# Hybrid attention and convolution block: the shift and gate rows of the conditioning vector on TensorE alone, in four 32-column strips

### What does this kernel compute?

```python
def reference(x, c, w_ada, b_ada, g_pre, w_in, w_dw, b_dw, g_cnorm, b_cnorm, w_pw2, b_pw2, w_out, g_post):
    c_act = jax.nn.silu(c)                       # (1, 1024)
    mod = c_act @ w_ada + b_ada                  # (1, 3072)
    shift, scale, gate = jnp.split(mod, 3, axis=-1)
    h = rmsnorm(x, g_pre) * (1.0 + scale) + shift
    q, k, v, g_att, q_i, k_i, w_i, u_glu, g_conv = jnp.split(h @ w_in, SPLIT_POINTS, axis=-1)
    # each query attends to the 256 keys with the highest indexer score
    y_att = dsa_sparse_attention(q, k, v, q_i, k_i, w_i) * jax.nn.silu(g_att)
    y_conv = conformer_conv(u_glu, ...) * jax.nn.silu(g_conv)    # glu, 31 taps, layernorm, swish, matrix
    y = jnp.concatenate([y_att, y_conv], axis=-1) @ w_out
    return x + gate * rmsnorm(y, g_post)
```

### Which lines change?

The shift row's eight chunks all go to TensorE, as products with 32 columns of weights, of which column 0 holds the chunk of `c_act` and the others hold zeros. Chunk k writes the 32 PSUM partitions from 32 * (k % 4), so each half takes eight products into four strips, two into each. The product that turns the row into columns sums the strips, as it now contracts over 128 partitions. The gate row's products are of the same kind, sixteen of them, put where TensorE waits for the convolution's sum; ScalarE copies the four partial rows, and the product with ones that was there before sums them. VectorE's two shift partials, ScalarE's eight gate products and GpSimd's seven gate additions are gone. The gate weights are loaded whole, into the place of `scale_w`/`ag_w`, once the last product with `ag_w` is done. The search is as before.

```diff
...
@@ -90,13 +88,13 @@
         r1 = region(32 * K)
         scale_w = at("scale_w", r1, [P, KC, KC, P])
         ag_w = at("ag_w", r1, [P, 2 * CC, KC, P])
+        gate_w = at("gate_w", r1, [P, KC, D])
         sc = at("sc", r1, [P, NH, T])
 
         r2 = region(32 * K)
         xt = at("xt", r2, [P, KC, T])
         q_w = at("q_w", r2, [P, CC, KC, P])
         ga_w = at("ga_w", r2 + 16 * K, [P, KC, HALF])
-        gate_w = at("gate_w", r2, [P, GATE_SLOTS - 2, D])
         brow = at("brow", r2, [P, D])
         xres = at("xres", r2 + 16 * K, [P, D])
         og = at("og", r2 + 20 * K, [P, D])
...
@@ -164,14 +161,14 @@
         kk = new("kk", [P, T])
         xs = new("xs", [P, T])
         xsb = new("xsb", [P, T])
-        shift_part = at("shift_part", place[0] - 4 * K, [P, 2, HALF])
         ndm = new("ndm", [P, T])
         nd = new("nd", [P, T], F16)
         v = new("v", [P, TB, HD])
         shp = new("shp", [P, T])
-        srow = at("srow", place[0] - 4 * K, [1, T])
+        srow = at("srow", place[0] - 4 * K, [P, T])
         q = new("q", [P, NH, P], F32R)
         parts = new("parts", [P, 2, 2, P])
+        c_pad = at("c_pad", place[0] - 2 * K, [P, KC, 32])
         vrow = at("value_row", r5 + 4 * K, [1, HD])
         ones = new("ones", [P, P])
         small = new("small", [P, 128])
...
@@ -336,8 +333,7 @@
         GROUPS = (range(0, 4), range(4, 6), range(6, 8))
         O_BANK = [4, 4, 4, 4, 7, 7, 4, 4]
 
-        SHIFT_DVE = (range(0, 4), range(2, 6))
-        SHIFT_PE = [[k for k in range(KC) if k not in SHIFT_DVE[n]] for n in range(2)]
+        GATE_PART = (2, 4)
 
         def shift_landed(half, k):
             return s_shift_w[2 * half + k // HC + (half == 1 and k >= 6)]
@@ -355,11 +351,6 @@
         assert pool_steps[-1][0]
 
         diagonals = [(c, DVE_TAPS + n) for c in range(CC) for n in range(PE_TAPS)]
-
-        def gate_slot(k):
-
-            n = k % GATE_SLOTS
-            return gate_w0[:, n, :] if n < 2 else gate_w[:, n - 2, :]
 
         def two(bank, n=T):
 
@@ -400,24 +391,18 @@
             load(q_w[:], w_q, s_qw)
             sp.wait_ge(s_srow, 2)
             load(gc_w[:], w_gc, s_gcw)
-            sp.wait_ge(s_lg, NI)
-            for k in range(2):
-                load(gate_slot(k), w_gate[k], s_gw[k])
             load(ga_w[:], w_ga, s_gaw)
+            load(pw2_w[:], w_pw2, s_pw2w)
+            load(gpost[:], g_post, s_post)
+            sp.wait_ge(s_agp, 2 * CC)
+            for k in range(KC):
+                load(gate_w[:, k, :], w_gate[k], s_gw[k])
             sp.wait_ge(s_qp, 1)
-            for k in range(2, GATE_SLOTS):
-                load(gate_slot(k), w_gate[k], s_gw[k])
-            for k in range(GATE_SLOTS, KC):
-                sp.wait_ge(s_gadd, max(1, k - GATE_SLOTS))
-                load(gate_slot(k), w_gate[k], s_gw[k % GATE_SLOTS])
+            load(brow[:], b_gate, s_post)
             sp.wait_ge(s_dgu, 1)
             load(wo[:, CC:KC, :], w_out[:, CC:KC, :], s_wo[1])
-            load(pw2_w[:], w_pw2, s_pw2w)
-            load(gpost[:], g_post, s_post)
             sp.wait_ge(s_sc, 2 * NH)
-            sp.wait_ge(s_gadd, KC - 1)
             load(wo[:, 0:CC, :], w_out[:, 0:CC, :], s_wo[0])
-            load(brow[:], b_gate, s_post)
             sp.wait_ge(s_gap, 1)
             load(xres[:], x_res, s_xres)
             for j in range(2):
@@ -457,12 +442,26 @@
 
             def shift_row(half):
 
-                sums = [(shift_landed(half, k), 16, c_act[:, k:k + 1], shift_w[:, half, k, :]) for k in SHIFT_PE[half]]
-                sums.insert(4 * half, (s_spart, half + 1, ones[:, 0:1], shift_part[:, half, :]))
-                for n, (ready, count, one, other) in enumerate(sums):
-                    pe.wait_ge(ready, count)
-                    ins = nc.tensor.matmul(psum[0:1, BANK_OWN, :], one, other, start=(n == 0), stop=(n == len(sums) - 1))
+                if half == 0:
+                    pe.wait_ge(s_cpad, 1)
+                for k in range(KC):
+                    strip = 32 * (k % 4)
+                    pe.wait_ge(shift_landed(half, k), 16)
+                    ins = nc.tensor.matmul(psum[strip:strip + 32, BANK_OWN, :], c_pad[:, k, :], shift_w[:, half, k, :],
+                                           start=(k < 4), stop=(k >= 4))
                 ins.then_inc(s_srow, 1)
+
+            def gate_partials():
+
+                pe.wait_ge(s_relu, NI)
+                pe.wait_ge(s_u, CC)
+                for k in range(KC):
+                    strip = 32 * (k % 4)
+                    pe.wait_ge(s_gw[k], 16)
+                    for a in range(2):
+                        ins = nc.tensor.matmul(psum[strip:strip + 32, GATE_PART[a], :], c_pad[:, k, :],
+                                               gate_w[:, k, halves(a)], start=(k < 4), stop=(k >= 4))
+                ins.then_inc(s_gpart, 1)
 
             def shift_columns(half):
 
@@ -472,7 +471,7 @@
                     pe.wait_ge(s_shift, 1)
                 for k in range(HC * half, HC * half + HC):
                     last = nc.tensor.matmul(psum[:, BANK_COL, SHR + k:SHR + k + 1], srow[:, k * P:(k + 1) * P],
-                                            ones[0:1, 0:1], start=True, stop=True)
+                                            ones[:, 0:1], start=True, stop=True)
                 last.then_inc(s_shr, 1)
 
             def key_bias(half):
@@ -655,6 +654,7 @@
 
             for n in range(CC):
                 if n == CC - 1:
+                    gate_partials()
                     conv_mean()
                 own_product(BANK_GC, gc_w, n, s_gcp)
 
@@ -671,6 +671,8 @@
             for n in range(2 * NH):
                 if n >= 4:
                     pe.wait_ge(s_sce, n - 3)
+                if n == 2:
+                    pe.wait_ge(s_gkept, 2)
                 bank = SCORE_BANK[n % 4]
                 nc.tensor.matmul(psum[:, bank, :], q[:, n // 2, :], k_hi[:, halves(n % 2)], start=True, stop=False)
                 nc.tensor.matmul(psum[:, bank, :], q[:, n // 2, :], k_lo[:, halves(n % 2)], start=False, stop=True)\
@@ -697,7 +699,7 @@
 
             def gate_rows(a):
 
-                pe.wait_ge(s_gadd, KC - 1)
+                pe.wait_ge(s_gkept, 2)
                 if a == 0:
                     pe.wait_ge(s_gas, 1)
                 else:
@@ -818,7 +820,7 @@
                                      scale=rstd[:, b:b + 1]).then_inc(s_kvs, 1)
             for half in range(2):
                 act.wait_ge(s_srow, half + 1)
-                nc.scalar.copy(srow[:, halves(half)], psum[0:1, BANK_OWN, :]).then_inc(s_srs, 1)
+                nc.scalar.copy(srow[:, halves(half)], psum[:, BANK_OWN, :]).then_inc(s_srs, 1)
                 if half == 1:
                     make_diagonals(13, DIAGS_ACT)
                 act.wait_ge(s_shift, half + 1)
@@ -859,13 +861,6 @@
                                                    scale=col("w_dw", TAPS * (2 * pair + c) + k))
                     ins.then_inc(s_prod, 1)
                 conv_steps[0] += n
-
-            def gate_product(k):
-                act.wait_ge(s_gw[k % GATE_SLOTS], 16 * (k // GATE_SLOTS + 1))
-                if k == 0:
-                    act.wait_ge(s_srow, 2)
-                nc.scalar.activation(gate_slot(k) if k else gate_bc[:], gate_slot(k), ACT.Copy, scale=c_act[:, k:k + 1])\
-                    .then_inc(s_gprod, 1)
 
 
             act.wait_ge(s_kk, 2)
@@ -897,9 +892,6 @@
             nc.scalar.copy(vrow[:], psum[0:1, BANK_ROW, 0:HD]).then_inc(s_kept, 1)
             products(len(act_steps) - conv_steps[0])
 
-            for k in range(3):
-                gate_product(k)
-
 
 
             def keep_value_bias():
@@ -941,11 +933,11 @@
                                          bias=col("b_pw2", n)).then_inc(s_pwb, 1)
 
             keep_value_bias()
-            gate_product(3)
+            act.wait_ge(s_gpart, 1)
+            for a in range(2):
+                nc.scalar.copy(gate_bc[:, halves(a)], psum[:, GATE_PART[a], :]).then_inc(s_gkept, 1)
             keep_mean()
-            gate_product(4)
             square()
-            gate_product(5)
             keep_variance()
             diagonal()
             keep_rstd()
@@ -960,8 +952,6 @@
                         swish(c)
                 if n == BIAS_AFTER:
                     pointwise_bias()
-                if n in GATE_AFTER:
-                    gate_product(GATE_SLOTS + GATE_AFTER.index(n))
                 if n == SIGN_AFTER:
 
                     act.wait_ge(s_theta, 1)
@@ -1070,30 +1060,17 @@
                 link(V.tensor_scalar(tmp, tmp, -0.5, 1.5, ALU.mult, ALU.add))
                 link(V.tensor_tensor(dst, dst, tmp, ALU.mult))
 
-            def shift_partial(half):
-
-                for k in SHIFT_DVE[half]:
-                    dve.wait_ge(shift_landed(half, k), 16)
-                    dst, w, c = shift_part[:, half, :], shift_w[:, half, k, :], c_act[:, k:k + 1]
-                    if k == SHIFT_DVE[half][0]:
```

(39 more changed lines are left out.)

### What did one profiled run look like?

How to read it: one execution, slowest core, us unless ns; L and a number is a source line. 1 busy time by engine, 2 the same in 40 slices (tenths; PEclk the granted TensorE clock), 3 DMA queues, 4 the chain that set the end, 5 groups by cost and what they waited for, 6 DMA issues and landing times.

```text
span 212.8 us, 2877 instructions; the slowest of 8 cores (208.9 to 212.8 us)
## 1 busy us (share of the span) xinstructions
PE 160.2 (75%) x978; PEld 131.7 (62%) x978; DVE 165.6 (78%) x348; ACT 101.5 (48%) x212; POOL 90.3 (42%) x94
## 2 busy tenths in 40 slices
PE   0279787899999999999990009999990079899970
PEld 0278776771489899999980009659630058797830
DVE  1838989789353499999999999999999957984123
ACT  2043342486651594963995004595338056373130
POOL 0004565411388147894986004699406404500001
PEclk9999999997999999999998555999998558999998
DMA  5999999999999989105601995000000394000002
GB/s 143 303 323 313 332 325 344 329 313 323 323 337 348 336 301 339 63 5 189 208 0 30 398 279 180 2 0 3 2 0 0 102 370 120 3 0 0 3 0 99
DMA packets 7070, 37.70 MB, mean 177 GB/s; under 512 B 784, under 2 KB 912, under 8 KB 5264
## 3 DMA queue, kind: packets, MB, share of 16 engines
q1 hardware_dynamic: 7056, 37.52, 54.3%
HBM read 36.99 MB, written 0.52 MB: 176 GB/s over the span
## 4 chain that ended last, share of the span: by engine, by line
DVE 53%; PE 25%; DMA 10%; issue 4%; SPq 4%; ACT 2%; DVEq 0%; POOLq 0%; POOL 0%; ACTq 0%
DVE tie L1230 19%; DMA scale_w<-w_scale 10%; DVE yc L1172 6%; PE psum L464 5%; PE psum L731 4%; SPq L376 4%; PE psum L716 3%; PE psum L752 3%; DVE small L1244 3%; DVE small L1246 3%; DVE pr L1294 2%; DVE parts L1053 2%; PE psum L494 2%; DVE xsb L1277 2%; DVE parts L1050 1%
## 5 line engine op out<-in xcount | busy, mean ns | idle before, releaser
L442 PE MATMUL psum<-kvp,xt 128*128 128x192 f32 x128 | 24.4, 349 | 1.4 <-DMA xt<-x_t 1.4
L1359 POOL TENSOR_TENSOR sqacc<-sqacc,sq 128x1024 f32<-128x1024 f32 x6 | 14.2, 2374 | 26.3 <-ACT sq L797 26.3
L442 PEld LDWEIGHTS psum<-kvp,xt 128*128 128x128 f32 x128 | 22.5, 205 | 1.5 <-issue 1.5
L858 ACT ACTIVATE prod<-u,colt 128x128 f32<-128x128 f32 x60 | 18.9, 389 | 8.8 <-DVE u L1181 8.0
L1414 POOL TENSOR_TENSOR yp<-yp,prod 128x256 f32<-128x256 f32 x30 | 21.9, 729 | 2.3
L1393 POOL TENSOR_TENSOR gate_bc<-gate_bc,gate_w 128x1024 f32<-128x1024 f32 x7 | 17.8, 2537 | 9.6 <-ACT gate_w L867 9.2
L1230 DVE TENSOR_SCALAR_CACHE_REDUCE tie<-lower,small 128x1024 f16<-128x1024 uint16 x16 | 20.5, 1278 | 0.5
L716 PE MATMUL psum<-colt,pr 128*128 128x128 f32 x64 | 10.2, 312 | 13.3 <-ACT pr L973 13.3
L1053 DVE SCALAR_TENSOR_TENSOR parts<-scale_w,small,parts 128x128 f32<-128x128 f32 x48 | 20.0, 472 | 0.0
L1230 DVE TENSOR_SCALAR_CACHE_REDUCE tie<-upper,small 128x1024 f16<-128x1024 int16 x15 | 19.1, 1272 | 0.2
L716 PEld LDWEIGHTS psum<-colt,pr 128*128 128x128 f32 x64 | 8.7, 165 | 16.1 <-ACT pr L973 14.4
(11 more groups left out here) (202 smaller groups left out, 378.2 us busy)
## 6 DMA issues: line engine op xcount, KB each, us to landing
scale_w<-w_scale SPq DMA_DIRECT2D x8, 512.0 KB, 14.0
xt<-x_t SPq DMA_DIRECT2D x8, 512.0 KB, 17.3
ag_w<-w_ag SPq DMA_DIRECT2D x4, 1024.0 KB, 23.0
gate_w<-w_gate SPq DMA_DIRECT2D x8, 512.0 KB, 5.6
wo<-w_out SPq DMA_DIRECT2D x2, 2048.0 KB, 9.3
shift_w<-w_shift SPq DMA_DIRECT2D x3, 1024.0 KB, 24.6
q_w<-w_q SPq DMA_DIRECT2D x1, 2048.0 KB, 29.3
gc_w<-w_gc SPq DMA_DIRECT2D x1, 2048.0 KB, 20.7
```

The lines of the kernel that those rows point to most:

```text
L442: last = nc.tensor.matmul(psum[:, b // 2, (b % 2) * KV:(b % 2 + 1) * KV], xt[:, j, b * P:(b + 1) * P], kvp[:, j % 2, :], start=(j == 0 and ...
L858: ins = nc.scalar.activation(prod[:, step % PRODS, c, :], u[:, 2 * pair + c, k:k + P], ACT.Copy, scale=col("w_dw", TAPS * (2 * pair + c) + k))
L1359: G.tensor_tensor(sqacc[:], sqacc[:], sq[:, j % 2, :], ALU.add).then_inc(s_sqa, 1)
```

### How long did it take before?

| | |
|---|---|
| time before, median of 3 runs | 214.49 us |
| profiled execution, its own time and its span | 214.63 us, 212.8 us |
| spans of the eight cores | 208.9 to 212.8 us |
| busy share of the span: PE, DVE, ACT, POOL | 75%, 78%, 48%, 42% |
| chain that ended last, share by engine: DVE, PE, DMA | 53%, 25%, 10% |
| second half of the shift row on TensorE, L464 | 55.18 to 59.56 us |
| first product with `ag_w`, L529 | from 60.54 us in the chain |
| DMA engines' busy share, 41 to 80 us | 0.91 to 1.04 in each stretch |
| search, from the first count to the last bit | 77.80 to 157.81 us |
| TensorE idle until the convolution's sum is ready, L627 | 16.8 us |
| first gate addition of GpSimd, L1393 | 112.99 to 115.34 us |
| a tap of VectorE (L1172) with GpSimd idle / during its additions | 0.34 us / 0.76 us |
| VectorE, 128 x 1024 of 32-bit floats, L1270 and L1274 | 0.75 us and 1.22 us |

### Faster or slower?

The kernel now needs 0.79% more time.

The changed kernel took 216.7 us (median; 215.2 to 219.1). It was slower than the kernel before by the factor 1.0079, 95% interval 1.0042 to 1.0115: clear of the noise, though less than 1%. The forecast was 208.0 us, 3% faster. The factor goes by fast executions alone (214.1 to 215.7 us before); eight of the 13 executions of before fell in a slower state of the chip, at 220.5 to 224.6 us.

A forecast was written before the change was run, and what follows sets the result against it. It took TensorE's shift row, then the `ag_w` DMA, and much later VectorE's search, mask and softmax as bounds. Gains of 0.8 + 1.7 + 4.0 = 6.5 us took 214.5 to 208.0 us, range 205.3 to 211.6.

The forecast's parts named there:

- The strips run side by side, a half row costs 2 to 3.5 us: Shift row on TensorE: strips work in parallel, so a half costs about four passes, 2 to 3.5 us.
- TensorE then waits for the `ag_w` weights, so only 0.8 us reach the search: Ahead of the search: `ag_w` lands at 59.1 to 59.8 us, so of nearly 3 us only about 0.8 count.
- the front's term: Start of the kernel to start of the search: about 0.8 us gained.
- One tap gets 1.7 us back: Search: one tap takes 2.11 us during GpSimd's first gate addition, 0.34 with GpSimd idle; 1.7 us back.
- Comparison and predicated copy get 4.0 us back: Behind the search: 2.72 and 3.31 us, each stuck behind a GpSimd addition, fall to 0.75 to 1.22; about 4.0 back.
- The gate products hide in TensorE's idleness: Gate row on TensorE: its products fit into 16.8 us of idleness and cost nothing, even one after another (14 us).
- GpSimd's late passes keep their place and cost what they did: Beside the heads: GpSimd's bias and post-norm work on the gate keeps its place and its cost there.
- The way to a slower kernel: Shift row: strips run serially, first half at half clock; 10 us added in front, less 5.7 behind: 218.8 us; slower 0.05.
- Serial products at the clock of before: Shift row on TensorE: strips one after another at the earlier clock would give some 213 us.

### Why was the prediction wrong?

**The main cause.** The shift row in strips leaves TensorE without enough work, its clock falls to half, and it stays there for up to 20 us, a stretch in which TensorE's products are what the search waits for. The front (start of the kernel to start of the search) was forecast 0.8 us shorter and became 5.3 us longer on the slowest core, 4.3 us on average. The granted clock was 0.50 (1.2 of 2.4 GHz) for 9 to 20 us of each core's stretch from 44 to 80 us, against 0 to 3 us before. Proof by addition: six products that nobody reads, placed in the two pauses, cost 5.7 us of TensorE, kept the clock at 1.00 on all cores between 44 and 80 us and brought the front from 81.5 to 75.0 us on average and the kernel from 216.7 to 211.9 (from 1.008 to 0.980 of the kernel before). With the shift row alone put back as it was, the front was at 76.7 us and the kernel took 211.8 us.

**The second cause.** It was forecast that GpSimd's last two passes over the gate row (bias and post-norm weight) keep their place beside the softmax, and their cost. They did not keep their place. Before the change the load of the bias row was asked for at 166.0 to 168.9 us, behind the gate weights and a part of the output weights, and landed 9.2 to 11.8 us later. On five cores it landed after VectorE's attention gate had started, and on just these five the gate ran in 0.68 us; on the three others it was held up. The change moved this load forward, to 98.7 to 106.3 us, landed by 117 us. Now GpSimd's first pass follows straight on ScalarE's copy of the gate row and starts 0.2 to 0.4 us ahead of the attention gate on all eight cores, and on all eight the gate takes 2.66 to 2.70 us. This reading is from the traces alone; moving only the load back was not tried.

What follows is a row maximum of 2.66 instead of 1.22 us (before the change one or two row maxima were held up as well, to 1.95 us or more, on every core). On core 0 TensorE then idles 1.34 us and runs the next 7 us at half clock; of the four cores that stood at 1.00 otherwise, three had such a dip of 7 us and one of 14. The stretch from the first row maximum to the last product went from 37.1 to 41.0 us on average. With these passes held back until the row maxima are made it took 35.9 us and the kernel 211.6; on the kernel before, the same edit gave only 1.4 us in the stretch (213.3 us in all).

Point by point:

- *The strips run side by side, a half row costs 2 to 3.5 us.* Right: 1.92 us for sixteen passes at full clock, 3.64 us at half. One column at a time the sixteen took 7.03 us.
- *TensorE then waits for the `ag_w` weights, so only 0.8 us reach the search.* This is the step that failed: the front's term in the sum was a gain of 0.8 us, and it was a loss of 5.3 us on the slowest core, 4.3 on average. The wait was seen and counted as lost gain. On core 5 it came as forecast, 2.46 us up to 58.95 us. What such a wait does to the clock, and what the stretch behind it then costs, was not counted: on that core the clock stood at 0.50 from 60 to 72 us. The trace before already held rows of a low clock behind a pause (0.63 from 48 to 52 us on core 6, behind a pause of 0.38 us; 0.50 from 128 to 132 us, behind 16.8 us of idleness), and the short dip ended while the 512-column passes of the old shift row ran. The prediction had low clock in it, but only as a price if the strips ran one after another. By the Trainium skill, "TensorE: Matmul & The Clock Gate", section "What's actually happening", throttled is the normal state and activity releases it; the run with added products agrees, with 1.00 in place of 0.50. With the clock held, the front did better than forecast, 75.0 us on average against 77.2 before.
- *One tap gets 1.7 us back.* Right: the search went from 80.2 to 78.3 us on average, and on core 6 the longest tap went from 2.11 to 0.88 us.
- *Comparison and predicated copy get 4.0 us back.* Right: 2.72 to 0.75 us and 3.31 to 1.29 us, 10.6 to 6.6 us for the stretch on every core. The Trainium skill, "SBUF — State Buffer", section "SBUF: two separate sides", has GpSimd and VectorE (in a 2-port mode or with two SBUF inputs) take a shared pair of ports by an exclusive lock for a whole instruction, whoever starts first. These rows agree, and so does the attention gate, with 0.68 us where it started first and 2.66 where GpSimd did.
- *The gate products hide in TensorE's idleness.* Right: 32 passes took 3.68 us, and TensorE still idled 11.4 us behind them.
- *GpSimd's late passes keep their place and cost what they did.* Wrong by 3.9 us on average: this term was put at nothing, although the diff moves the load that set their place.
- *The way to a slower kernel.* The forecast named serial strips (218.8 us with half clock). The sign of the danger, half clock in front, was right; the mechanism was not, as it came from the strips being fast. Serial products at the clock of before were put at some 213 us. As one-column products one after another they took 217.2 us, with a front 3.3 us and a softmax stretch 2.6 us longer than before on average: the second cause acted there too.

With both losses repaired and the change left in, the kernel took 204.7 us (ratio 0.957, 0.949 to 0.964). Search and mask gave 1.8 and 4.0 us, as forecast; the rest comes from a front of 75.1 us (77.2 before the change) and a softmax stretch of 35.9 (37.1 before), and only 0.8 us of that was forecast.

Left open: why the clock falls behind the held-up gate in some cases and not in others. TensorE idled 1.17 to 1.25 us on the three cores of before that were held up, and kept its full clock; it idled 1.30 to 1.35 us on the four of the changed kernel that stood at 1.00 otherwise, and lost it. Also open is what decides whether a dip in front lasts 3 or 20 us: in one execution with the same instructions (the changed kernel with GpSimd's passes held back), a core was back at full clock at 55 us and another at 72 us, and the front ended at 73.1 and 82.5 us.

### What carries over to other kernels?

Work taken off TensorE also takes away what keeps its clock up. Before making a stretch of it shorter, look at what it waits for next, and at the granted clock of the rows behind existing pauses; if the stretch behind the pause is bound by TensorE, price it at half clock too, and fill the pause with products that nobody reads. When work of GpSimd or VectorE moves, or a load that one of them waits for, look again at every pair of their operations on SBUF that may now start in the other order: here an earlier load of one bias row was enough.

### What was not expected of the hardware?

- TensorE can be busy 100% of the time and stay at half clock: on core 0 it was busy 1.00 of the time at 0.50 of the clock from 58 to 72 us, with 128 x 128 weights on 1, 128 and 158 columns. With the added products ahead of them the same instructions ran at 1.00 throughout.
- Products of a single weight column did not bring the clock down: 7.03 us of them ran at 1.00, twice, and on seven of eight cores the clock held from 44 to 80 us.
- The length of a dip is not a property of the kernel alone: 2 to 20 us on the eight cores of one execution. With eight cores the slowest one decides, so the long dip is paid nearly every time: none of 13 executions of the changed kernel took less than 215.2 us.
